# The second FFN product by seven half products, with all four weight sums made on VectorE

### What is the reference?

```python
gu = rmsnorm(h, g_pre_ffn) @ w_ffn_in        # 2048 -> 2 x 5632
g, u = jnp.split(gu, 2, axis=-1)
h = h + rmsnorm((jax.nn.silu(g) * u) @ w_ffn_out, g_post_ffn)   # 5632 -> 2048
```

### What was edited?

The hidden blocks 4 to 43 are taken as 20 pairs (`OUT_PAIRS`), and the second product is made as 2 x 2 block products too: (token halves, hidden block of a pair) by (hidden block of a pair, two of the four column blocks). A group is four pairs by one pair of column blocks; there are 10 groups (`OUT_GROUPS`), each of seven products in two steps, so 14 steps (`STEPS`) of 12 matmuls of 512 columns on a weight block of 128 x 1024 each. Partial results add up in PSUM chains of two banks (`CHAINS`); ACT copies the first product's two banks into another chain, and DVE adds banks into `acc` twelve times a group (`read_out`, `EVICTED`). The weight blocks come in pieces laid out by the host (a change of layout only).

Of a group's weight blocks, four kinds are sums. DVE makes all of them, two halves each (`out_sum`, `fourth_sum`). The left operands of the seven products (three blocks of hidden values and four sums) are made once a pair, while the first product runs: GpSimd makes six sums of 128 x 256 and three low parts (`operands`), ACT the high parts. ACT's queue stores them to `xop_dram` (256 KB an operand), and SP loads them back, 1 MB for each product and four pairs (`fetch_operand`). VectorE no longer splits the hidden block.

The hidden blocks 0 to 3 go by plain products at the end, 48 matmuls for each of the four column blocks (`N_TAIL`). Two matmuls into banks 6 and 7 are new at the start (they open a chain whose contents ACT copies in). GpSimd takes no part in the second product but for the last pair's operands at its start.

```diff
+OUT_PAIRS = (FT - CH) // 2
+OUT_K = 4
+OUT_GROUPS = 2 * OUT_PAIRS // OUT_K
+STEPS = 2 * PRODUCTS
...
+OPERAND = (0, 3, 4, 1, 5, 2, 6)
+CHAINS = (((2, 3), (4, 5), (6, 7)), ((0, 1), (4, 5), (2, 3)), ((6, 7), (4, 5), (0, 1)))
+CHAIN_OF = (0, 1, 2, 0, 2, 1, 2)
+EVICTED = ((1, 1, 1), (2, 1, 0), (3, 0, 0), (4, 1, 1), (5, 1, 0), (6, 0, 1))
+READS = 2 * len(EVICTED)
+SUMS = 6
+SUM_STEP = {8: (1, 0), 9: (2, 0), 10: (1, 1), 11: (3, 0), 12: (2, 1), 13: (3, 1)}
+SUM_COUNT = {(1, 0): 1, (2, 0): 2, (1, 1): 3, (3, 0): 4, (2, 1): 5, (3, 1): 6}
+SUM_FIRST = {2: ((1, 0),), 3: ((2, 0),), 4: ((1, 1),), 5: ((3, 0), (2, 1)), 6: ((3, 1),)}
...
+            def fetch_operand(c, j):
+                if c:
+                    sp.wait_ge(op_done, OPS_OUT + STEPS * (2 * c - 1) + 2 * j + 2)
+                for which in range(2):
+                    sp.wait_ge(h_stored[which], 16 * (which + 1) * OUT_K * (c + 1))
+                sp.dma_start(xop[j][:].rearrange("p k a t -> p k (a t)").bitcast(F32),
+                             xop_dram.ap()[OUT_K * c:OUT_K * c + OUT_K, OPERAND[j]].rearrange("k p a -> p k a")).then_inc(
+                                 xop_landed[j // 2], 16)
...
+            for n in range(OUT_GROUPS):
+                reload = n % 2 and n < OUT_GROUPS - 1
+                if reload:
+                    for j in range(4):
+                        fetch_operand((n + 1) // 2, j)
+                sp.wait_ge(lo_ready, LO_OUT + STEPS * n + (STEPS - 1 + 3))
+                if n == 0:
+                    sp.wait_ge(h_stored[1], 32 * OUT_PAIRS)
+                if n + 2 < OUT_GROUPS:
+                    fetch_pieces(n + 2)
+                if reload:
+                    for j in range(4, PRODUCTS):
+                        fetch_operand((n + 1) // 2, j)
...
+            def take(tile, i, x, y):
+                nc.gpsimd.tensor_tensor(value(tile, i), x, y, ALU.subtract).then_inc(h_summed, 1)
+
+            def low_in_place(tile, parts):
+                nc.gpsimd.tensor_tensor(tile[:, parts, 1], tile[:, parts, 1].bitcast(F32), tile[:, parts, 0].bitcast(F32),
+                                        ALU.subtract).then_inc(h_lo_ready, 1)
+
+            def operands(i, first=False):
+
+                pool.wait_ge(hid_ready, i * 2 + (CH + 1))
+                if first:
+                    for slot in range(2):
+                        pool.wait_ge(hid_stored[slot], 16 * (CH // 2))
+                else:
+                    pool.wait_ge(h_stored[1], i * 32)
+                take(h_sums, 0, value(h_even, 0), value(h_even, 1))
+                take(h_sums, 3, value(h_even, 1), value(h_even, 0))
+                pool.wait_ge(h_summed, i * SUMS + 2)
+                pool.wait_ge(h_hi_ready, i * 3 + 1)
+                low_in_place(h_even, slice(0, 1))
+                pool.wait_ge(hid_ready, i * 2 + (CH + 2))
+                take(h_sums, 1, value(h_sums, 3), value(h_odd, 1))
+                take(h_sums, 2, value(h_odd, 1), value(h_even, 1))
+                pool.wait_ge(h_summed, i * SUMS + 4)
+                take(h_even, 1, value(h_odd, 1), value(h_odd, 0))
+                pool.wait_ge(h_summed, i * SUMS + 5)
+                nc.gpsimd.tensor_tensor(value(h_sums, 3), value(h_even, 1), value(h_sums, 0), ALU.add).then_inc(h_summed, 1)
+                pool.wait_ge(h_hi_ready, i * 3 + 2)
+                low_in_place(h_odd, slice(0, 2))
+                pool.wait_ge(h_summed, i * SUMS + SUMS)
+                pool.wait_ge(h_hi_ready, i * 3 + 3)
+                low_in_place(h_sums, slice(0, 4))
+
+            operands(0, first=True)
+            with pool.Fori(1, OUT_PAIRS) as i:
+                operands(i)
...
+            def store_sums(r, odd, i):
+                act.wait_ge(h_lo_ready, r * 6 + 3 * odd)
+                store_operands(i, h_odd, 2, 1, 1)
+                store_operands(i, h_sums, 4, 1, 3)
...
+                        if j == 2 and q % 2 == 0 and before:
+                            act.wait_ge(h_summed, r * (2 * SUMS) + (q // 2) * SUMS)
+                            high_in_place(h_sums, slice(0, 4))
+                        if j == 4 and q % 2 == 0 and before:
+                            store_sums(r, q // 2, r * 2 + (q // 2 - 1))
+                        if j == 3 and q % 2:
+                            act.wait_ge(h_lo_ready, r * 6 + (1 + 3 * (q // 2)))
+                            store_operands(r * 2 + q // 2, h_even, 1, 0, 0)
...
+            for v in range(STEPS * OUT_GROUPS):
+                n, u = divmod(v, STEPS)
+                act.wait_ge(op_done, OPS_OUT + v + 1)
+                if u == 1:
+                    (a, _), _, (b, _) = CHAINS[n % 3]
+                    if n:
+                        act.wait_ge(out_read, READS * (n - 1) + 6)
+                    else:
+                        act.wait_ge(combined, OPS_OUT)
+                    nc.scalar.copy(bank[:, b:b + 2], bank[:, a:a + 2]).then_inc(first_kept, 1)
+                if v + 4 < STEPS * OUT_GROUPS:
+                    step_high(v + 4)
+                else:
+                    m, half = divmod(v + 4 - STEPS * OUT_GROUPS, 2)
+                    split_hi(N_TAIL + m, (N_TAIL + m) % 2, half)
...
+            def out_sum(n, which, i):
+
+                a11, _, a21, a22 = (pieces[i] for pieces in out_raw(n))
+                if which == 1:
+                    dve.wait_ge(lo_ready, LO_OUT + STEPS * (n - 1) + (10 + i + 3) if n else LO_OUT - 2 + i + 3)
+                    dve.wait_ge(three_landed[n % 2][i], FOUR_OUT + 48 * (n // 2) + 48)
+                    dst, x, y = w_raw[:, i], a21, a22
+                elif which == 2:
+                    dve.wait_ge(three_landed[n % 2][i], FOUR_OUT + 48 * (n // 2) + 48)
+                    dst, x, y = a21, a21, a11
+                else:
+                    dve.wait_ge(lo_ready, LO_OUT + STEPS * n + (i + 3))
+                    dve.wait_ge(w_summed, SUMS_OUT + SUMS * n + SUM_COUNT[2, i])
+                    dst, x, y = a11, w_raw[:, i], a11
+                nc.vector.tensor_tensor(dst, x, y, ALU.add).then_inc(w_summed, 1)
+
+            def fourth_sum(n, i):
+                a11, a12, _, _ = (pieces[i] for pieces in out_raw(n))
+                dve.wait_ge(w_summed, SUMS_OUT + SUMS * n + SUM_COUNT[3, i])
+                dve.wait_ge(lo_ready, LO_OUT + STEPS * n + (2 + i + 3))
+                dve.wait_ge(a12_landed[n % 2], FOUR_OUT + 32 * (n // 2) + 32)
+                nc.vector.tensor_tensor(w_raw[:, i], a11, a12, ALU.add).then_inc(out_four, 1)
+
+            def read_out(n, idx):
+
+                j, th, half = EVICTED[idx // 2]
+                t, fb = 2 * th + idx % 2, 2 * half + n % 2
+                src = bank[:, CHAINS[n % 3][CHAIN_OF[j]][idx % 2]]
+                dve.wait_ge(op_done, OPS_OUT + STEPS * n + 2 * j + 2)
+                if READS * n + idx > 5:
+                    dve.wait_ge(out_read, READS * n + idx - 5)
+                if n < 2 and j in (1, 2, 3, 6):
+                    ins = nc.vector.tensor_copy(acc[:, fb, t], src)
+                else:
+                    ins = nc.vector.tensor_tensor(acc[:, fb, t], acc[:, fb, t], src, ALU.add)
+                ins.then_inc(out_read, 1)
...
-                        if j == 1 and not (first and q == 0):
-                            dve.wait_ge(hid_hi_ready, f)
-                            nc.vector.tensor_tensor(hid_st[:, (q + 1) % 2, 1], gu[:].rearrange("p a t -> p (a t)"),
-                                                    hid_st[:, (q + 1) % 2, 0].bitcast(F32),
-                                                    ALU.subtract).then_inc(hid_lo_ready, 1)
...
+            for v in range(STEPS * OUT_GROUPS):
+                n, u = divmod(v, STEPS)
+                if u >= 3:
+                    read_out(n, u - 3)
+                elif u == 0 and n:
+                    read_out(n - 1, READS - 1)
+                if v + 4 < STEPS * OUT_GROUPS:
+                    step_low(v + 4)
+                else:
+                    m, half = divmod(v + 4 - STEPS * OUT_GROUPS, 2)
+                    split_lo(N_TAIL + m, (N_TAIL + m) % 2, half)
+                if u in (1, 2):
+                    fourth_sum(n, u - 1)
+                if u in SUM_STEP and n + 1 < OUT_GROUPS:
+                    out_sum(n + 1, *SUM_STEP[u])
+            read_out(OUT_GROUPS - 1, READS - 1)
+
...
+            def out_step(n, j, i):
+
+                v = STEPS * n + 2 * j + i
+                pe.wait_ge(lo_ready, LO_OUT + v + 3)
+                slot = (LO_OUT + v) % 4
+                banks = CHAINS[n % 3][CHAIN_OF[j]]
+                high, low = (w[:, slot].rearrange("p s c -> p (s c)") for w in (w_hi, w_lo))
+                for kk in range(2):
+                    cols = slice(kk * T, (kk + 1) * T)
+                    for tt in range(2):
+                        hi, lo = (xop[j][:, 2 * i + kk, part, tt * P:(tt + 1) * P] for part in range(2))
+                        out = bank[:, banks[tt]]
```

(63 more changed lines are left out.)

310 lines of the change are left out of this document (180 added, 130 removed).

### What did one profiled run look like?

The page is one execution under the profiler, slowest core; times in us unless marked ns, Lnnn a source line. Parts: engine busy times, 40 slices in busy tenths (PEclk is TensorE's granted clock), DMA queues, the critical chain, the costliest instruction groups (busy, mean ns, idle before and its releaser), DMA issues.

```text
span 2778.5 us, 41235 instructions
## 1 busy us (share of the span) xinstructions
PE 2746.9 (99%) x16596; PEld 2461.2 (89%) x16596; DVE 1667.4 (60%) x2097; ACT 999.8 (36%) x1323; POOL 18.2 (1%) x25
## 2 busy tenths in 40 slices
PE   8999999999999999999999999999999999999997
PEld 7999888888888888879999999999998888888886
DVE  7888555555554432386888888888883232224534
ACT  7333333333334322353444444444442111213422
POOL 0000000000000000000000000000000000000000
PEclk9999999999999999999999999999999999999999
DMA  6433422222235444254333333433337253443322
GB/s 252 152 114 135 141 76 87 80 76 82 84 103 158 141 142 145 91 190 160 122 132 134 117 147 113 151 113 143 122 116 286 91 184 105 150 166 114 134 94 106
DMA packets 158154, 364.68 MB, mean 131 GB/s; under 512 B 17126, under 2 KB 51294, under 8 KB 155486
## 3 DMA queue, kind: packets, MB, share of 16 engines
q1 hardware_dynamic: 146160, 325.26, 34.3%
q10 hardware_dynamic: 11886, 37.87, 3.5%
HBM read 321.08 MB, written 42.00 MB: 131 GB/s over the span
## 4 chain that ended last, share of the span: by engine, by line
PE 87%; issue 10%; ACT 1%; DVE 1%; DMA 1%; SPq 0%; POOL 0%; DVEq 0%; POOLq 0%
PE bank L2191 10%; PE bank L2193 10%; PE bank L2192 10%; PE bank L2113 10%; PE bank L2112 10%; PE bank L2111 10%; PE bank L1952 8%; PE bank L1953 8%; PE bank L1954 8%; PE bank L1985 1%; DMA x_f<-xT 0%; DVE resid_b L1649 0%; PE bank L2260 0%; ACT x_f L766 0%; PE bank L1998 0%
## 5 line engine op out<-in xcount | busy, mean ns | idle before, releaser
L731 ACT CAST w_hi<-w_raw 128x1024 fp32r<-128x1024 f32 x290 | 292.0, 1049 | 938.4 <-PE bank L2193 527.1
L1184 DVE TENSOR_TENSOR w_lo<-w_raw,w_hi 128x1024 fp32r<-128x1024 f32 x288 | 341.1, 1222 | 456.3 <-ACT w_hi L731 456.3
L2111 PE MATMUL bank<-act_hi,w_hi 128*128 128x256 f32 x1664 | 471.4, 283 | 2.4 <-DVE act_lo L1275 1.4
L2112 PE MATMUL bank<-act_lo,w_hi 128*128 128x256 f32 x1664 | 471.2, 283 | 0.0
L2113 PE MATMUL bank<-act_hi,w_lo 128*128 128x256 f32 x1664 | 471.2, 283 | 0.0
L2111 PEld LDWEIGHTS bank<-act_hi,w_hi 128*128 128x128 f32 x1664 | 319.6, 192 | 2.9 <-DVE act_lo L1275 1.6
L2112 PEld LDWEIGHTS bank<-act_lo,w_hi 128*128 128x128 f32 x1664 | 319.7, 192 | 0.1
L2113 PEld LDWEIGHTS bank<-act_hi,w_lo 128*128 128x128 f32 x1664 | 319.7, 192 | 0.0
L1952 PE MATMUL bank<-act_hi,w_hi 128*128 128x512 f32 x752 | 296.4, 394 | 1.4 <-DVE w_lo L1184 1.4
L1953 PE MATMUL bank<-act_lo,w_hi 128*128 128x512 f32 x752 | 293.2, 390 | 0.0
L1954 PE MATMUL bank<-act_hi,w_lo 128*128 128x512 f32 x752 | 293.1, 390 | 0.0
(11 more groups left out here) (261 smaller groups left out, 5396.0 us busy)
## 6 DMA issues: line engine op xcount, KB each, us to landing
w_raw<-w_in SPq DMA_DIRECT2D x92, 512.0 KB, 4.2
w_raw<-w_ffn_out SPq DMA_DIRECT2D x88, 512.0 KB, 4.4
w_a_even<-w_ffn_in SPq DMA_DIRECT2D x80, 512.0 KB, 5.3
w_a_odd<-w_ffn_in SPq DMA_DIRECT2D x60, 512.0 KB, 4.4
hid_dram<-hid_st ACTq DMA_DIRECT2D x44, 512.0 KB, 5.1
w_raw<-w_ffn_in SPq DMA_DIRECT2D x36, 512.0 KB, 5.1
w_raw<-w_out SPq DMA_DIRECT2D x32, 512.0 KB, 4.4
w_raw<-w_ple_gate SPq DMA_DIRECT2D x32, 512.0 KB, 4.1
```

The lines of the kernel that those rows point to most:

```text
L731: nc.scalar.copy(w_hi[:, 2 * par + half], w_raw[:, half]).then_inc(hi_ready, 1)
L1184: nc.vector.tensor_tensor(w_lo[:, 2 * par + half], w_raw[:, half], w_hi[:, 2 * par + half].bitcast(F32), ALU.subtract).then_inc(lo_ready, 1)
L2111: nc.tensor.matmul(out, w_hi[:, slot, k], hi, start=k == 0, stop=False)
L2112: nc.tensor.matmul(out, w_hi[:, slot, k], lo, start=False, stop=False)
```

### What were the times without the change?

| | |
|---|---|
| three runs | 2779.51, 2779.70, 2779.93 us (median 2779.7) |
| the profiled execution | 2780.32 us, span 2778.5 us |
| first FFN product by sevens | ends at 2090.8 us of the span, 40 blocks of 20.15 us |
| second FFN product | 2090.8 to 2569.5 us, 2112 matmuls |
| norm, embedding and output behind it | to 2778.5 us |

### What was predicted before the run?

PE's matmul streaming was taken as the bound. Terms -54.4 + 0.45 + 0.5 (first product) + 1 + 0.5 (seams) = -52 us, from 2779.7 to 2727.7 us; range 2723 to 2762.

### Faster or slower?

New time over old: 0.9819, so faster.

The changed kernel takes **2729.56 us** (median of 4 runs, 2728.66 to 2729.82) beside 2779.78 (2779.51 to 2779.93) for the kernel before: ratio 0.9819, 95% interval [0.9802, 0.9836], 50.2 us less. The forecast was 2727.7. The profiled execution took 2728.66 us with a span of 2726.5; of the 52.0 us by which its span is shorter, 1.8 lie ahead of everything that the change touches (the first product begins at 1280.9 in place of 1282.7), so the changed stages gave back 50.2.

The account below looks back on a forecast made before the run.

Parts of the forecast that it names:

- PE's matmuls, -54.4: Second product: 1680 matmuls in place of 1920 at the old 0.2267 us each, 54.4 us less.
- DVE in the second product, 0: Second product: DVE, 85 to 92% full, keeps up with PE's 38.1 us a group; cost 0.
- the cover of the eighth read: Second product, each group: the eighth read is done 1.1 us before the seventh product (step 12) needs it.
- rival C: Second product: the eighth read is late in each group; +15 us, 2743 us; chance 0.08.
- D: Second product: DVE, not PE, sets the pace and the gain is given back; 2780 us; chance 0.04.
- The first product, 0.5: First product: GpSimd's operand work may hold DVE back, but PE hardly waits; 0.5 us taken.
- rival A: First product: GpSimd holds DVE back in part, PE waits for late splits; 30 us, 2757 us; chance 0.16.
- the room: First product: DVE time free after the change, 6.6 us a pair of blocks, against 5.5 us lost to GpSimd.
- Rival B: First product: GpSimd's 11.8 us a pair falls wholly on DVE's two-input work; 104 us, 2831 us; chance 0.08.
- The seam into the second product, 1 us: Start of the second product: PE waits for DVE's last combination, loads land in time; 1 us taken.
- 0.45: Start of the chains: the two new opening matmuls add 0.45 us.
- The seam into the tail, 0.5: Start of the tail: first weights' split ends near 10.4 us, PE asks at 10.9; 0.5 us taken.

Follow-up runs that it names:

- The small sums: The changed kernel with its four sums of weight blocks cut from 1024 to 128 columns: 2729.93 us, ratio 0.9822.
- the fills: The changed kernel with four more GpSimd memsets of 1024 columns a pair, which read nothing from SBUF: 2729.75 us, ratio 0.9819.

### Why was the prediction right, by its own steps?

**PE's matmuls, -54.4: right.** A step is 2.72 us and the matmuls keep their 0.2267. The one wait of 1.0 us that the prediction allows inside the old products lies at 65.9 us, ahead of both, so they had none; this changes nothing in the sum.

**DVE in the second product, 0: right.** 85 to 92% was forecast and 84% measured; the cover of the eighth read is 1.05 us where 1.1 was worked out; rival C's mechanism exists, and two more instructions in its way cost 14.3 us. The small sums show that nothing there is paid for; D is out. The one wait in this stage, 1.1 us in the first group, came from the seam and is counted there; the prediction gave the read that it waits for 2.4 us or more of cover, and in the other groups it has 2.3.

**The first product, 0.5: right (0 measured), and nearer to rival A than 0.16 says.** 8 us of GpSimd a pair were taken and 7.6 are held; a share of 0.69 was taken to fall on DVE, and 4.9/7.6 = 0.64 did; 5.5 us lost were forecast, 4.9 measured. That 8 came so near is partly luck: it was chosen between bounds of 3.7 and 11.8 us, and at the upper one the stage would have lost time. What had been left open was settled as exclusion, by meetings in the trace and by the fills. Rule and trace agree here: the Trainium skill, "SBUF — State Buffer", section "Who interferes with whom", names the lock between a VectorE instruction with two SBUF inputs and a GpSimd instruction that reads SBUF, and exempts one that only writes and, outside VectorE's two-port modes, a VectorE instruction with one SBUF input (here 1.23 us beside a fill, and 418 ns for the combinations, whose other input is in PSUM); and by "GPSIMD Engine Reference", section 3.1, of the Trainium skill, 4497 ns for 2048 columns, an estimate for 1024 is 2.25 us, and 2.27 was measured (for the 3328 elements of a pair the same figure gives 7.3 us, where the prediction's estimate said about 8). What the prediction overstated is the room: it set 6.6 us free against 5.5, but with some 2 us left a pair three instructions of 0.60 already cost 10 us. Rival B's number needed 9.2 us kept from DVE; its mechanism is real, and ACT's queue, which no rival named, brings the cost to 54 us with 3.6 us more of GpSimd's work a pair.

**The seam into the second product, 1 us: mis-sized.** It cost 2.0 + 1.1, and 0.5 in the matmuls beside these waits: 3.6. The step that failed is "the first two operands and a piece are 2.6 MB with 14.4 us before use". They went out 3.3 us later, behind a wait of SP for a low part, and with more pieces ahead of them; that made the 2.0. The 1.1 came of a late piece and of GpSimd's last pair; the prediction names the latter ("up to 3 us if GpSimd's last pair pushes DVE") but leaves it out of its 1 us. This is the whole difference: -54.4 + 0.45 + 3.6 = -50.35, measured -50.2.

**The seam into the tail, 0.5: 0.** The tail's first matmul starts 0.2 us after the product's last, 2474.1 behind 2473.9.

### What carries over to other kernels?

Before lending work to GpSimd, count whether both engines would read SBUF at once: in these runs GpSimd then held VectorE up for as long as it worked, unless VectorE was idle or read one operand from SBUF at most, so a sum that VectorE makes in 1.14 us cost it 1.7 when lent. Judge margin by the place before the deadline, not by the busy share (two instructions: 14 us in one place of a group, 3 in another, half of them a lowered clock). In every in-order queue list what stands behind each wait: ACT's store cost 30 us when GpSimd was late, and SP's pieces made an opening wait of 2.0, or of 5.3 with DVE further behind. Read small differences by stage and not by the total.

### What did the runs show of the hardware?

A GpSimd subtraction record beside a busy VectorE is more than half waiting: 1.6 us at 256 columns for 0.60 of work. Its work was 0.60, 1.16 and 2.27 us for 256, 512 and 1024 columns of two SBUF inputs, some 2.2 ns a column, where a fill of 1024 columns took 0.96 us and disturbed nothing. PE's clock fell to its lower level for 3.4 us behind an opening wait of 2 us in some profiles and not in others. What stays open is what decides that, and how the loss with three and six more subtractions divides between DVE's time and ACT's wait for GpSimd's sum.
